# Attention of the second block: two heads' score and value products issued in turns on the two halves of the array

## The edit

The scores of two heads are issued in the even turns, small products of both heads first, then the larger ones of both: head 2t has rows 0 to 63 of the array, head 2t+1 rows 64 to 127. The value products of two heads are issued in the even turns too, from turn 4 on, and write partitions 0 to 63 and 64 to 127 of one bank. For the first value block each head has one product over all 256 query columns where it had two of 128; the second value block adds to columns 128 to 255. The transposes stay one head a turn. The turned probabilities have a third buffer, for which the bias rows move to the second half of the layer-norm rows' place, and ScalarE waits for the value product that read the buffer before it fills it again.

```diff
-        BI = put("bias_rows", [P, 3, S], at=a + 44 * KB + 4608)
-        PTA = put("probs_a_t", [P, 2, 384], at=a + 44 * KB + 7680)
+        BI = put("bias_rows", [P, 3, S], at=gbc_at + 4 * KB)
+        PTA = put("probs_a_t", [P, 3, 384], at=a + 44 * KB + 4608)
...
-                def scores(j):
-                    t, hh = divmod(j, 2)
-                    lo, hi = 64 * hh, 64 * hh + 64
-                    if j == 0:
+                def score_pair(t):
+                    if t == 0:
                         pe.wait_ge(*past("free_A", (s, "ka", 0)))
-                    bank = topen((s, "sc", j), "D")
-                    pe.matmul(bank[:, 0:P], QA[lo:hi, t, 0:P], KA[lo:hi, t // 4, 0:P], start=True, stop=True)
-                    pe.matmul(bank[:, P:384], QA[lo:hi, t, P:S], KA[lo:hi, t // 4, :], start=True, stop=True).then_inc(*inc("tile_done", (s, "sc", j)))
+                    bank = [topen((s, "sc", 2 * t + hh), "D") for hh in range(2)]
+                    part = [slice(64 * hh, 64 * hh + 64) for hh in range(2)]
+                    for hh in range(2):
+                        pe.matmul(bank[hh][:, 0:P], QA[part[hh], t, 0:P], KA[part[hh], t // 4, 0:P], start=True, stop=True)
+                    for hh in range(2):
+                        pe.matmul(bank[hh][:, P:384], QA[part[hh], t, P:S], KA[part[hh], t // 4, :], start=True, stop=True).then_inc(*inc("tile_done", (s, "sc", 2 * t + hh)))
...
-                    pe.matmul(o[:, 0:P], v[:, 0, :], pt[:, 0:P], start=True, stop=True)
-                    pe.matmul(o[:, P:S], v[:, 0, :], pt[:, P:2 * P], start=True, stop=False)
-                    ins = pe.matmul(o[:, P:S], v[:, 1, :], pt[:, 2 * P:3 * P], start=False, stop=True)
...
+                def mix_pair(t):
+                    pe.wait_ge(*past("free_A", (s, "pt", 2 * t + 1)))
+                    pe.wait_ge(*past(*(("free_D", (s, "oa", t - 2)) if t >= 2 else ("y_free", (s - 1, 1)))))
+                    bank = y_bank(2 + t % 2)
+                    o = [bank[64 * hh:64 * hh + 64, :] for hh in range(2)]
+                    v = [VA[:, :, (2 * (t // 4) + hh) * 64:(2 * (t // 4) + hh + 1) * 64] for hh in range(2)]
+                    pt = [PTA[:, (2 * t + hh) % 3, :] for hh in range(2)]
+                    for hh in range(2):
+                        pe.matmul(o[hh][:, 0:S], v[hh][:, 0, :], pt[hh][:, 0:S], start=True, stop=True)
+                    for hh in range(2):
+                        ins = pe.matmul(o[hh][:, P:S], v[hh][:, 1, :], pt[hh][:, 2 * P:3 * P], start=False, stop=True, skip_group_check=True)
+                    ins.then_inc(*inc("tile_done", (s, "oa", t)))
...
-                    if j < 16:
-                        scores(j)
+                    if j < 16 and j % 2 == 0:
+                        score_pair(j // 2)
                     if 2 <= j < 18:
                         turn(j - 2)
-                    if j >= 3:
-                        mix(j - 3)
+                    if j >= 4 and j % 2 == 0:
+                        mix_pair(j // 2 - 2)
...
                         act.wait_ge(*past("tile_done", (s, "pt", j - 2)))
-                        evac((s, "pt", j - 2), PTA[:, j % 2, :], src=y_bank(j % 2)[:, 0:384])
+                        if j >= 5:
+                            act.wait_ge(*past("tile_done", (s, "oa", (j - 5) // 2)))
+                        evac((s, "pt", j - 2), PTA[:, (j - 2) % 3, :], src=y_bank(j % 2)[:, 0:384])
```

## The program it belongs to

```python
def one_block(args):
    qi, ki, vi, i = args
    s = jnp.einsum('bqkgd,bskd->bkgqs', qi, ki) + bias
    valid = in_band & ((i > 0) | key_in_own_block)
    s = jnp.where(valid, s, NEG_INF)
    m = jnp.maximum(s.max(-1, keepdims=True), sk)
    p = jnp.exp(s - m)
    p = p / (p.sum(-1, keepdims=True) + jnp.exp(sk - m))
    return jnp.einsum('bkgqs,bskd->bqkgd', p, vi)
```

```python
hcat = x @ w_in
qa, ka, va, qkv_b, beta_raw, dt_raw, z, gate_raw = jnp.split(hcat, SPLIT_POINTS, axis=-1)
...
qkv_b = jax.nn.silu(causal_depthwise_conv(qkv_b, conv_w))
```

## Where the time went without the edit

| what | value |
|---|---|
| time, median of 3 | 2264.43 us (2263.5 to 2264.8) |
| span of the profiled execution | 2263.8 us |
| PE busy | 2168.8 us (96%) |
| DVE busy | 1559.0 us (69%) |
| ACT busy | 1133.0 us (50%) |
| chain that ended last | PE 74%, DVE 15%, ACT 5%, issue 3% |
| PE, scores, lines 850 and 851, both mixers | 15.5 and 19.0 us, 64 instructions each |
| PE, value products, lines 871, 872, 873, both mixers | 13.8, 12.2, 12.2 us, 64 instructions each |
| first mixer's loop, first and last work of head 0 and head 15 on PE | from about 1006 to about 1142 us |

### Profiler output for the unedited kernel

The page is one execution under the profiler, slowest core; times in us unless marked ns, Lnnn a source line. Parts: engine busy times, 40 slices in busy tenths (PEclk is TensorE's granted clock), DMA queues, the critical chain, the costliest instruction groups (busy, mean ns, idle before and its releaser), DMA issues.

```text
span 2263.8 us, 36177 instructions
## 1 busy us (share of the span) xinstructions
PE 2168.8 (96%) x15272; PEld 1997.2 (88%) x15272; DVE 1559.0 (69%) x1871; ACT 1133.0 (50%) x1500; POOL 352.8 (16%) x306
## 2 busy tenths in 40 slices
PE   4889999999999999999999999999999999999998
PEld 4668998887899899999899899999999988998997
DVE  6888897698755754569865774465456996757545
ACT  2344444796544443456664453344345767445342
POOL 2112324331110210030021140022003001112000
PEclk9899999999999999999999999999999999999999
DMA  9749894444365455665442465546566554235552
GB/s 358 240 143 333 300 329 152 119 115 126 133 215 191 157 198 187 166 190 150 122 118 70 149 205 183 181 149 220 185 182 168 154 136 112 94 124 183 194 189 93
DMA packets 304982, 396.96 MB, mean 175 GB/s; under 512 B 48032, under 2 KB 263706, under 8 KB 304821
## 3 DMA queue, kind: packets, MB, share of 16 engines
q1 hardware_dynamic: 285440, 336.75, 46.5%
q0 software_dynamic: 18496, 57.59, 8.1%
q10 hardware_dynamic: 884, 0.30, 0.1%
HBM read 393.53 MB, written 1.07 MB: 174 GB/s over the span
## 4 chain that ended last, share of the span: by engine, by line
PE 74%; DVE 15%; ACT 5%; issue 3%; DMA 1%; POOL 0%; SPq 0%; DVEq 0%; ACTq 0%; POOLq 0%
PE tiles L522 15%; PE tiles L523 15%; PE tiles L524 15%; PE y_rows L522 7%; PE y_rows L523 7%; PE y_rows L524 7%; DVE weights_lo L1439 4%; PE tiles L935 2%; ACT weights_hi L1053 2%; DVE ada_acc L1487 2%; DMA ada_ring<-in_ada_w_dram 1%; ACT xt L1090 1%; PE tiles L653 1%; PE tiles L629 1%; DVE rnn_gates L1769 1%
## 5 line engine op out<-in xcount | busy, mean ns | idle before, releaser
L1439 DVE TENSOR_TENSOR weights_lo<-weights_raw,weights_hi 128x2048 fp32r<-128x2048 f32 (+2 forms) x316 | 765.5, 2431 | 433.2 <-ACT weights_hi L1053 432.5
L522 PE MATMUL tiles<-xt_hi,weights_hi 128*128 128x256 f32 (+1 forms) x3200 | 911.6, 285 | 16.1 <-ACT xt L1090 7.0
L523 PE MATMUL tiles<-xt_lo,weights_hi 128*128 128x256 f32 (+1 forms) x3200 | 905.8, 283 | 0.0
L524 PE MATMUL tiles<-xt_hi,weights_lo 128*128 128x256 f32 (+1 forms) x3200 | 905.8, 283 | 0.0
L1053 ACT ACTIVATE weights_hi<-weights_raw 128x2048 fp32r<-128x2048 f32 (+2 forms) x316 | 592.3, 1878 | 218.0 <-PE y_rows L524 165.7
L522 PEld LDWEIGHTS tiles<-xt_hi,weights_hi 128*128 128x128 f32 (+1 forms) x3200 | 607.2, 190 | 31.9 <-issue 24.6
L523 PEld LDWEIGHTS tiles<-xt_lo,weights_hi 128*128 128x128 f32 (+1 forms) x3200 | 607.5, 190 | 2.7
L524 PEld LDWEIGHTS tiles<-xt_hi,weights_lo 128*128 128x128 f32 (+1 forms) x3200 | 607.4, 190 | 0.0
L522 PE MATMUL y_rows<-weights_hi,hid_hi 128*128 128x512 f32 x608 | 239.4, 394 | 0.5 <-DVE weights_lo L1439 0.5
L523 PE MATMUL y_rows<-weights_lo,hid_hi 128*128 128x512 f32 x608 | 237.8, 391 | 0.0
L524 PE MATMUL y_rows<-weights_hi,hid_lo 128*128 128x512 f32 x608 | 237.4, 390 | 0.0
(11 more groups left out here) (367 smaller groups left out, 2767.4 us busy)
## 6 DMA issues: line engine op xcount, KB each, us to landing
weights_raw<-in_ffn_w_dram SPq DMA_DIRECT2D x132, 1024.0 KB, 5.0
weights_raw<-in_mlp_w_dram SPq DMA_DIRECT2D x64, 1024.0 KB, 6.1
weights_raw<-in_w_in_dram SPq DMA_DIRECT2D x52, 1024.0 KB, 5.2
ada_ring<-in_ada_w_dram POOLq DMA_DIRECT2D x76, 512.0 KB, 5.3
weights_raw<-in_rnn_w_in_dram SPq DMA_DIRECT2D x16, 768.0 KB, 4.8
weights_raw<-in_w_in_dram SPq DMA_DIRECT2D x32, 256.0 KB, 4.3
weights_raw<-in_w_branch_a_dram SPq DMA_DIRECT2D x32, 256.0 KB, 4.8
weights_raw<-in_w_branch_b_dram SPq DMA_DIRECT2D x8, 1024.0 KB, 5.2
```

Of the source, the lines that this page charges most:

```text
L522: pe.matmul(o, a, c, start=first, stop=False)
L523: pe.matmul(o, a, d, start=False, stop=False)
L524: return pe.matmul(o, b, c, start=False, stop=last)
L1439: dve.tensor_tensor(slot_view(WLO, m, NSPL), slot_view(RAW, m, NRAW), slot_view(WHI, m, NSPL).bitcast(F32), ALU.subtract).then_inc(*inc("l ...
```

## Timing with the edit

New time over old: 1.003, so close to no change.

The changed kernel takes 2270.79 us (median of 6, 2268.27 to 2271.95), the kernel before 2263.97 us beside it. The ratio is 1.003, with a 95% interval of 1.002 to 1.004: it is 6.8 us slower. The prediction was 2261.2 us. The profiled execution has a span of 2269.2 us, 5.4 us more than before.

The account below looks back on a forecast made before the run. The prediction took TensorE to be full in the loop with VectorE close behind, then ScalarE and VectorE to set the pace. Gains of 1.3 + 0.5 - 0.2 = 1.6 us a mixer, 3.2 us in two, gave 2261.2 us (2256.5 to 2264.2).

Parts of the forecast that it names:

- the halves of the array overlap: Scores and value products in the loop: if the two halves run side by side, a pair saves about 1.6 us, 0.8 us a turn.
- 26 us were named as the most: TensorE's saving over 16 heads in two mixers: 26 us in all at the most, most of which can't reach the end.
- VectorE keeps the convolution turns at its own pace: Convolution turns: VectorE needs 7.87 us of an 8.07 us turn, none of its work goes away, so TensorE waits for it.
- The first z slot: After turn 11's transposes, where TensorE can come 2.2 us earlier: the first z slot ends up to 3 us earlier.
- ScalarE's tanh behind it: Behind the first z slot: the tanh also needs VectorE's silu, which ends at about 1098.8, so 1.3 us is gained.
- TensorE's savings after the convolution: Turns 12 to 18: ScalarE and VectorE set the pace, TensorE's savings mostly become waits; 0.5 us of gain allowed a mixer.
- the last value pair behind the last wait: End of the loop: the last pair's value products both stand behind the last wait, about 0.2 us lost a mixer.
- The other side named in the prediction: Halves don't overlap, changing between them costs more than saved, last pair delays output projection 1 us a mixer: 2266.5 us; slower 0.05.
- the forecast gain: Whole kernel: 1.3 + 0.5 - 0.2 = 1.6 us a mixer, 3.2 us in two.

## Afterwards

### Why the prediction was wrong

**The main cause.** The changed kernel is 6.8 us slower because in each of the two mixers the last slot of the z projection has to wait for a PSUM bank that ScalarE reads late (TensorE stands 6.8 us), and because TensorE comes back from that idle stretch at half its clock. The bank holds the norm sums, a small product of turn 13. Both costs follow from the place where the scores of head 15 are issued: with that one head's scores moved from turn 15 to turn 14 in the kernel before, and nothing else, it took 2272.37 us against 2263.58 us. Per mixer, from the profiled executions, in us from the first scores to ScalarE's copy of the last z slot:

| share of the loss, per mixer | us | how it is seen |
|---|---|---|
| lead, with the scores of heads 14 and 15 put back to one a turn, which takes the slot's bank wait away | -1.3 | 122.12, and 123.42 in the kernel before |
| the bank wait itself, at full clock | +2.05 | 124.17 in the changed kernel with TensorE's idle time filled by useless products, less 122.12 |
| half clock behind it | +2.50 | 126.67 in the changed kernel, less 124.17 |
| sum | +3.25 | 126.67 less 123.42 |

Two mixers give 6.5 us, and the medians differ by 6.8 us. Of the 6.8 us that TensorE stands, only 2.05 us reach ScalarE's copy at full clock, because TensorE was ahead of ScalarE there: without the bank wait, as in the kernel before, ScalarE copies the slot without having to wait for TensorE. Filling the idle time with 54 useless products, with the wait for the bank left as it is, brought the kernel from 6.8 us over before to 1.3 us over (2265.33 against 2264.04 us): most of the loss is the clock.

**What held: the halves of the array overlap.** The prediction left this open ("if they really run side by side") and said that a pair then saves about 1.6 us. The scores of two heads take 0.85 us and their value products 0.80 us, each what one head took before, so a pair saves 1.65 us. TensorE is busy 22.6 us less, where 26 us were named as the most; the 22.6 us also hold the work that ran slower at half clock.

**What held: VectorE keeps the convolution turns at its own pace.** It was foretold that TensorE would be held by VectorE, which needs 7.87 us of a turn of 8.07 us. After the change VectorE is still busy 19.51 of 20 us, and TensorE waits for its normalisation ten times, 6.7 us in all. Its transposes two turns apart start 15.76 us apart (at 1066.63 and 1082.39 us), which is 7.88 us a turn. The steps behind that came as foretold, too, each counted from the first scores. The first z slot was to end up to 3 us earlier, and ScalarE's copy of it starts at 90.35 us where it was 93.43 us. ScalarE's tanh behind it was to gain 1.3 us, held by VectorE's silu, and starts at 92.65 us where it was 93.92 us; VectorE's silu is what ended its wait.

**What failed: TensorE's savings after the convolution "mostly become waits", taken as free, with 0.5 us of gain.** This was the wrong step. From that tanh, 1.3 us ahead of before, to the last z slot, 3.25 us behind it, the term that was put at a gain of 0.5 us was a loss of 4.5 us a mixer. First, not every wait was one of an engine that is early anyhow. The prediction says nothing of the order in which the four banks are opened. Moving head 15's scores one place forward made the projection's last slot the fourth behind the norm sums, and that slot is needed soon. Second, a wait changed the speed of the work behind it: 27 products ran at half clock, 0.213 us and not 0.12 us apart.

**What was mis-sized: the last value pair behind the last wait, put at 0.2 us of loss.** In the changed kernel it cost nothing that can be seen: from the copy of the last z slot to the first copy behind the loop it is 19.73 us, and 19.78 us before. TensorE, made late by the bank wait, stands only 1.5 us ahead of the pair. But with the scores of heads 14 and 15 put back to one a turn, and the bank wait gone with that, the kernel still took 2266.97 us, 3.4 us over before: TensorE, being early, stood 4.6 us ahead of the last value pair, and the pair and the first products behind it ran at half clock. With 32 useless products in that gap it took 2262.21 us, and the end of the same stretch came 2.66 us a mixer earlier. So what can cost there is the clock, and not the order of the last two heads.

**The other side named in the prediction** (no overlap, costly changes between the halves, 2266.5 us) is not what happened. The time was slower for a cause that the prediction didn't have, and lies 6.6 us above the upper end of its range. Without the bank wait, and with the second gap filled, the kernel took 2262.21 us against 2264.04 us, inside the range and 1.8 us faster; the forecast gain was 3.2 us, and the profiled execution shows 1.25 us a mixer.

ScalarE's new wait for the third buffer and the moved bias rows were not tried by themselves. They are in the kernel that took 2262.21 us, and they are not in the kernel before with the scores alone in pairs, which took 2269.29 us. So they don't explain the loss.

### What to carry to other kernels

When buffers are handed out in a ring shared by several users, write down the sequence of openings before and after a change of order, and look at who is one ring length ahead of each item on the path: here one item moved by one place, in each of two mixers, cost 8.8 us. When a change makes TensorE, whose clock can fall, faster but leaves another engine as the limit, the saving turns into idle time, and idle time in one piece can cost more than it saved, because the work behind it runs slower; see where the idle time collects, and check the granted clock just behind it. Ten short waits of 0.4 to 1.4 us left the clock at 1.00 here, and single ones of 4.2 us and more did not.

### What the runs showed of the hardware that had not been expected

- TensorE came back at a granted clock of 0.50 from each idle stretch of 4.2, 4.6 and 6.8 us (windows of 5.0, 5.8 and 5.8 us from about its return on show it), with products 0.213 and not 0.12 us apart. Windows within these stretches show 0.80, 0.93 and 0.67. The waits of up to 1.5 us in this loop left it at 1.00.
- Products whose output nobody reads kept the clock at 1.00 through a gap of 6.8 us, and the time fell by 5.5 us (from 6.8 to 1.3 us over before), although the awaited read of the norm sums came no earlier: it starts 117.55 us after the first scores, and 117.52 us without the fillers.
- The value products overlap as the scores do: the four 256-column instructions of two heads start 0.48 us ahead of the next line. One after another they would take some 0.88 us, an estimate from the kernel before, where two instructions of 128 columns take 0.22 us (1052.73 to 1052.95).
